# Two chunks of a depthwise convolution move ahead of gate products on TensorE

### Which function is being tuned?

```python
def _rg_lru(xa, h0, wa, ba, wx, bx, lam):
    ...
    gate_a = jnp.einsum('bsnk,dnkj->dbsnj', xblk, wa.astype(f32)).reshape(2, B_, S_, D_A) + ba.astype(f32)[:, None, None, :]
    gate_x = jnp.einsum('bsnk,dnkj->dbsnj', xblk, wx.astype(f32)).reshape(2, B_, S_, D_A) + bx.astype(f32)[:, None, None, :]
    log_a = -LRU_C * jax.nn.sigmoid(gate_a) * jax.nn.softplus(-lam.astype(f32))[:, None, None, :]
    a = jnp.exp(log_a)
    u = jnp.sqrt(-jnp.expm1(2.0 * log_a)) * jax.nn.sigmoid(gate_x) * xa[None]
    h_f = _lin_scan(a[0], u[0], h0[:, 0], False)
    h_b = _lin_scan(a[1], u[1], h0[:, 1], True)
...
def _conformer_conv(xc, w, b, g, beta):
    v = xc[..., :D_C] * jax.nn.sigmoid(xc[..., D_C:])
    half = (CONV_C_W - 1) // 2
    v = _dwconv(v, w, b, half, half).astype(jnp.float32)
    ...
```

### What does the change do?

The chunks of tile 2 of group C are each called one place earlier on TensorE: chunk 0 ahead of the gates of head 7's first direction, chunk 1 between the two directions. On ScalarE the copies out of PSUM move in the same way. Nothing else differs.

```diff
-                gates(7, 0)
                 conv(2, 0)
+                gates(7, 0)
+                conv(2, 1)
                 gates(7, 1)
-                conv(2, 1)
                 conv(2, 2)
...
-                tanhs(7, 0)
                 conv_copy(2, 0)
+                tanhs(7, 0)
+                conv_copy(2, 1)
                 tanhs(7, 1)
                 exps(7, 0)
                 exps(7, 1)
-                conv_copy(2, 1)
                 conv_copy(2, 2)
                 roots(7, 0)
                 roots(7, 1)
```

More of the change, by code:

```diff
@@ L731, in tensor_engine @@
                     mods(n, 3)
+                conv(2, 0)
                 gates(7, 0)
-                conv(2, 0)
+                conv(2, 1)
                 gates(7, 1)
-                conv(2, 1)
                 conv(2, 2)
@@ L1257, in scalar_engine @@
                             cg_tanh(n // 2 - 1, c)
+                conv_copy(2, 0)
                 tanhs(7, 0)
-                conv_copy(2, 0)
+                conv_copy(2, 1)
                 tanhs(7, 1)
```

### What did one profiled run look like?

The page is one execution under the profiler, slowest core; times in us unless marked ns, Lnnn a source line. Parts: engine busy times, 40 slices in busy tenths (PEclk is TensorE's granted clock), DMA queues, the critical chain, the costliest instruction groups (busy, mean ns, idle before and its releaser), DMA issues.

```text
span 3807.4 us, 54205 instructions; the slowest of 8 cores (3789.9 to 3807.4 us)
## 1 busy us (share of the span) xinstructions
PE 3503.2 (92%) x22852; PEld 1945.3 (51%) x22852; DVE 1247.9 (33%) x1901; ACT 927.1 (24%) x1539; POOL 159.8 (4%) x306
## 2 busy tenths in 40 slices
PE   1379988989999999999998998998999999999997
PEld 1235545545555555555555554554555555555554
DVE  2335555133122121303125665524313121221216
ACT  3335575131000000000015767614000000000003
POOL 0000000000000000000000000000000000000000
PEclk9689999999999999999999999999999999999999
DMA  8986646636554566455564222433433333333333
GB/s 197 182 169 115 123 80 162 123 70 114 108 108 92 111 114 121 77 111 100 100 135 113 42 55 46 126 81 60 89 67 56 67 56 67 56 67 56 67 56 123
DMA packets 72124, 367.63 MB, mean 97 GB/s; under 512 B 8256, under 2 KB 16704, under 8 KB 35536
## 3 DMA queue, kind: packets, MB, share of 16 engines
q0 software_dynamic: 43376, 300.34, 43.4%
q1 hardware_dynamic: 28512, 63.82, 5.1%
HBM read 632.84 MB, written 31.54 MB: 174 GB/s over the span
## 4 chain that ended last, share of the span: by engine, by line
PE 83%; DMA 8%; ACT 3%; DVE 2%; issue 2%; SPq 2%; POOL 0%; DVEq 0%; POOLq 0%; ACTq 0%
PE ps L495 71%; PE ps L867 6%; DMA sb_ms<-ws 4%; DMA sb_wr<-ws 2%; PE ps L514 2%; SPq L411 2%; DMA sb_sc<-ws 2%; PE ps L532 1%; PE ps L582 1%; PE ps L588 1%; DVE sb_ms L1570 1%; DMA sb_x<-xT 1%; PE ps L522 0%; PE ps L823 0%; DVE sb_x L1770 0%
## 5 line engine op out<-in xcount | busy, mean ns | idle before, releaser
L495 PE MATMUL ps<-sb_hb,sb_wr 128*128 128x512 bf16 (+1 forms) x6912 | 1282.0, 347 | 38.9 <-DMA sb_wr<-ws 22.2
L495 PEld LDWEIGHTS ps<-sb_hb,sb_wr 128*128 128x128 bf16 x6912 | 677.4, 99 | 625.3 <-issue 71.3
L1328 ACT ACTIVATE sb_ms<-ps 128x512 f32<-128x512 f32 (+1 forms) x264 | 138.5, 525 | 2002.5 <-PE ps L495 2002.4
L1719 DVE TENSOR_TENSOR sb_ms<-sb_ms,ps 128x512 bf16<-128x512 f32 (+1 forms) x264 | 158.0, 599 | 1374.9 <-PE ps L495 1369.4
L495 PE MATMUL ps<-sb_hb,sb_sc 128*128 128x512 bf16 (+1 forms) x3168 | 580.2, 345 | 5.5 <-DMA sb_sc<-ws 5.5
L1743 DVE SCALAR_TENSOR_TENSOR sb_x<-ps,sb_modv,sb_x 128x512 f32<-128x512 f32 (+1 forms) x576 | 377.7, 661 | 378.2 <-PE ps L495 354.2
L495 PEld LDWEIGHTS ps<-sb_hb,sb_sc 128*128 128x128 bf16 x3168 | 309.1, 98 | 267.8 <-issue 9.1
L495 PE MATMUL ps<-sb_ms,sb_wr 128*128 128x512 bf16 (+1 forms) x2112 | 390.3, 345 | 4.6 <-DMA sb_wr<-ws 3.4
L495 PEld LDWEIGHTS ps<-sb_ms,sb_wr 128*128 128x128 bf16 x2112 | 204.4, 98 | 174.9 <-issue 8.4
L867 PE MATMUL ps<-sb_ms,sb_wr 128*128 128x512 bf16 (+1 forms) x1408 | 270.8, 351 | 18.0 <-DMA sb_wr<-ws 18.0
L1021 ACT ACTIVATE sb_sq<-sb_x 128x512 bf16<-128x512 f32 (+1 forms) x240 | 130.2, 556 | 415.6 <-DVE sb_x L1695 250.4
(11 more groups left out here) (134 smaller groups left out, 2045.8 us busy)
## 6 DMA issues: line engine op xcount, KB each, us to landing
sb_wr<-ws POOLq DMA_DIRECT2D x140, 1024.0 KB, 8.7
sb_ms<-ws POOLq DMA_DIRECT2D x79, 1024.0 KB, 12.5
sb_sc<-ws POOLq DMA_DIRECT2D x57, 1024.0 KB, 8.5
sb_x<-xs SPq DMA_DIRECT2D x32, 640.0 KB, 9.9
xs<-sb_x SPq DMA_DIRECT2D x64, 256.0 KB, 8.9
sb_x<-xT SPq DMA_DIRECT2D x16, 640.0 KB, 46.2
yT<-sb_x SPq DMA_DIRECT2D x32, 256.0 KB, 2.1
xs<-sb_x SPq DMA_DIRECT2D x32, 128.0 KB, 11.0
```

The lines of the kernel that those rows point to most:

```text
L495: ins = pe.matmul(out, lt, rh, start=(i == 0), stop=(i == len(mms) - 1))
L1328: act.activation(out=th[:, i % 2, 0:W], in_=ps[:, ring.of("gg", l, t, c), 0:W], func=AF.Silu,)._wait_ge(PE.sem, PE.at("gg", l, t, c)).then ...
L1719: v.tensor_tensor(out=ms[:, tl, t0:t0 + W], in0=th[:, FFN_TURN[(t, c)] % 2, 0:W], in1=ps[:, ring.of("uu", l, t, c), 0:W], op=ALU.mult,)._w ...
```

### How fast was the old version?

| | us |
|---|---|
| median of 3 runs | 3934.53 |
| lowest, highest | 3810.44, 4207.99 |
| the profiled execution, its own time | 3808.98 |
| span of that execution, slowest core | 3807.4 |
| TensorE busy | 3503.2 (92%) |
| VectorE busy | 1247.9 (33%) |
| ScalarE busy | 927.1 (24%) |
| TensorE's share of the chain that ended last | 83% |

### What was predicted before the run?

TensorE, busy for 92% of the span, bounds the kernel, here with ScalarE's handover to it. About 7.5 us earlier per layer, 5.5 kept; two layers give 11 us: 3809 - 11 = 3798 us, range 3786 to 3813.

### What happened to the run time?

Run time stayed within half a per cent, down by 0.4%.

| | before | after |
|---|---|---|
| median of 8 runs, us | 3813.81 | 3796.93 |
| lowest, us | 3810.14 | 3794.31 |
| profiled execution, its own time, us | 3808.98 | 3798.08 |
| span of that execution, slowest core, us | 3807.4 | 3796.5 |
| mean span of the eight cores, us | 3799.5 | 3787.8 |

The kernel is faster: the ratio of the times is 0.996, with a 95% interval of 0.9951 to 0.9969, or some 15 us (12 to 19).

The account below looks back on a forecast made before the run.

Parts of the forecast that it names:

- The pause: TensorE after the last small sums of head 7's input tiles: wait for ScalarE's copy shrinks from 7.71 to some 0.9 us.
- The clock, the mis-sized term: On TensorE, the chunk behind the gates ran in 7.44 us after the pause, 0.56 more than warm; that goes too.
- The part given back: Fourier products wait for PSUM banks emptied by a late tanh: next convolution 5.5 us earlier, last input tiles 7.5.
- Behind the next convolution: After the next convolution, head 7's scan and sum are just in time; the rest, weight loads included, moves with TensorE.
- The sum: Two layers together give 11 us: 3809 - 11 = 3798 us.
- The way to a slower kernel: Late chunk or bank holds up ScalarE's copy and tanh; last gates slip 1 to 2 us per layer: about 3812 us.

### Why was the prediction right?

The forecast was 3798 us, in a range of 3786 to 3813 and with 0.98 on a change within 2%. The kernel took 3796.93 us against 3813.81 before. The range was wide enough to hold even the 3808.98 us of the profiled execution before, so the test lies in the mechanism and in the net gain: 11 us forecast, 12 us in the traces. That closeness is in part luck, as two terms of the sum were too small and partly offset each other. Besides, one part of the change turned out to be idle. Times "after the copy" below are counted from the start of the bf16 copy that ScalarE writes for the gate products of the last head (L1137), and are means over the eight cores where no core is named.

**The cause.** Before, TensorE stood still for 7.7 us in each layer, until ScalarE had written that copy; the first chunk of the convolution, which doesn't need it, now runs in that pause. With this one move alone (chunk 0 ahead of the gates of the first direction) the kernel took 3798.35 us, a ratio of 0.9949 to before; with the other move alone (chunk 1 ahead of the gates of the second direction) the pause of 7.72 us stayed and it took 3816.21 us, a ratio of 1.0008. With a chunk of half the size in the pause, the last input tiles came 3.4 and 3.5 us earlier in the two layers, about its length (3.56 us), and the following convolution too.

**The pause.** It was to shrink from 7.71 to 0.9 us, and the gates were to start when they did. On the cores whose four gate matmuls are all on record 0.95 to 1.18 us are left, and the gates start 1.5 us after the copy's start both before and after, on three cores of layer 1 some 0.2 us later.

**The clock, the mis-sized term.** The prediction counted 0.56 us for the chunk that ran slowly behind the pause (7.44 against 6.88 us). It left out the gates of the first direction, which ran at half the clock too: from their start to the chunk's took 2.08 us before the change and 1.08 us after it. And the chunk of the core that the prediction read was a short one: over the eight cores it took 7.15 to 8.62 us before, 7.9 in the mean of layer 0 and 7.8 in that of layer 1. So the clock was worth 2.1 and 1.9 us in the two layers, not 0.56, and the last input tiles came 8.8 and 8.5 us earlier, not 7.5: 6.7 of pause and the clock.

**The part given back.** The prediction said that the Fourier products behind those tiles would wait for PSUM banks that ScalarE empties with a late tanh, and lose 2 of 7.5 us. They lost 2.3 and 2.2 us (the way from their start to the next convolution grew from 3.1 to 5.4 and 5.3 us). ScalarE's last tanh block of the gates was to start 1 to 1.5 us earlier, and the late tanh with it; the block came 2.1 and 1.8 us earlier and the tanh 2.9 and 2.7 (35.7 and 35.5 us after the copy before the change, 32.8 and 32.9 after it), but TensorE needed it 8.8 and 8.5 us earlier. Moving this tanh ahead of ScalarE's 4.48 us fill of the diagonal weights won 1.0 us back in each layer; with the first move alone the tanh came at 28.9 us and nothing was lost there. Together these show that the lateness of ScalarE's chain is the cause. The Trainium skill says in "PSUM — Partial Sum Buffer", section "Engine vs sequencer instructions", that ScalarE's queue is strictly first in, first out. The trace agrees, as in layer 0 the tanh started 32.8 us after the copy behind the fill, and 28.4 us after it when put ahead of the fill, so it had not been waiting for its input.

**Behind the next convolution** the rest was to move with TensorE. The next convolution came 6.5 and 6.4 us earlier, against 5.5 forecast, but VectorE's copy of the sum of head 7 out of PSUM only 6.3 and 5.7: that convolution itself ran slower after the change, 6.97 to 7.77 us on 15 of the 16 passes (eight cores, two layers) in place of 6.88.

**The sum.** So the two layers gained 12.0 us in the traces, against 11. The rest of the program didn't move with the change: the means of the other stretches add up to 3688.6 us before and 3688.9 us after. The ratio of the timed runs gives 15 us, 12 to 19. In the runs that it uses after the change the median of the eight cores' mean span is 3786.1 us, and in eight further runs of the kernel before it is 3802.0: 16 us, against 11.7 between the two profiled executions, of which the one before was faster than all of those eight. So 3 to 4 us more than these stretches show seem to be gained; where they come from stays open.

**What the prediction didn't see.** The second move, chunk 1 between the two directions of the gates, brings nothing. It spares TensorE 1.5 us of waits for banks of the tanh block, but it sets ScalarE's second tanh block behind another chunk, and the exponentials, roots and tanh behind that. With the first move alone the Fourier products met no wait, and VectorE's copy of the sums came 1.0 and 1.4 us earlier than with both. The timed runs don't resolve that.

**The way to a slower kernel** that the prediction named was that a late chunk, or its bank, would hold up ScalarE's copy out of PSUM, and with it the tanh block of the last gates. It did not come about. The last gates and the tanh block that reads them, on TensorE and ScalarE, layer 1, before (core 6) and after (core 0):

```profile
2365.89 1.02 PE L495 MATMUL ps<-sb_sc,sb_lruwb 128*128 128x512 bf16 x4
2366.68 2.42 ACT L1107 ACTIVATE sb_x<-ps,sb_lrup 128x512 f32<-128x512 f32 x4
...
2358.77 1.02 PE L495 MATMUL ps<-sb_sc,sb_lruwb 128*128 128x512 bf16 x4
2359.55 2.42 ACT L1107 ACTIVATE sb_x<-ps,sb_lrup 128x512 f32<-128x512 f32 x4
```

The block starts 0.79 us after its gates before the change and 0.78 us after it, the same on every core to 0.02 us. A loss came by another way: with the second move alone, TensorE's own order put the last gates behind a chunk, the Fourier products met the late tanh, and VectorE's copy of the sums came 2.8 and 2.4 us later.

### What carries over to other kernels?

Fill a pause with work that doesn't need what the pause waits for, and count the slower clock behind the pause into its price, gates or other small products included. Move only as much as the pause holds: a second piece, put between a producer and its reader on an engine that works in order, only sets the next link of that chain back. When stretches far from the change differ between cores by more than the effect, measure on every core from a nearby mark that the change doesn't move.

### What did the runs show of the hardware that was not expected?

Two short waits among small products can be followed by a lower clock too. After the change, the convolution behind the Fourier products took 6.97 to 7.70 us on the eight cores in layer 0 and 7.35 to 7.77 us on seven of them in layer 1, and 6.88 us, its time before the change, only on the eighth. The granted clock on core 2, by stretches: the waits of 1.05 and 0.35 us, the start of the convolution, and its rest.

```profile
core 2: us, PE busy (x) PEld busy (x) DVE busy (x) ACT busy (x) POOL busy (x), PEclk, DMA share, GB/s
2376.00:2381.00 5.00, 3.42 (x19) 1.35 (x18) 3.16 (x7) 4.18 (x11) 0.21 (x1) 0.83 0.82 143
2381.00:2383.00 2.00, 2.00 (x7) 0.76 (x7) 1.94 (x3) 2.00 (x5) 0.00 (x0) 0.58 0.84 176
2383.00:2388.00 5.00, 5.00 (x25) 2.23 (x24) 4.79 (x6) 0.33 (x1) 0.00 (x0) 1.00 0.00 2
```

The clock fell to 0.58 while TensorE worked, just behind the two waits. With the first move alone, where there are no such waits, this convolution took 6.88 us on all eight cores in both layers, and so it did on cores 4 to 7 with one tanh put ahead of the fill, where one wait of 0.85 to 0.92 us is left. The two waits don't always cost it: with the second move alone they stand on every core, and on four of the eight in layer 1 the convolution still took 6.88 us. What decides it is not shown. Most of what layer 1 gained less than layer 0 (5.7 against 6.3 us) is this.

The table loads of ScalarE stand in the timeline at 1.28 us each, with 0.01 to 0.02 us to the instruction on either side (2371.10 plus 2.62, the load at 2373.73, plus 1.28, then 2375.03). The Trainium skill, in "ScalarE: Activation LUTs", section "What ACT_TABLE_LOAD costs", has the same 1283 ns for the load but adds a drain of about 1380 ns to every switch; no such time stands here on either side of the load, so the measurement decides, at 1.3 us for this switch.
